# One branch projection multiplied in fp32 from raw weights, without high and low parts

## The edit

The two jobs of branch a (four weight units, 128x1024 each) go by `whole_rows_job`: one fp32 matmul per tile, straight from the raw unit, with the heads in fp32 in `a_tiles`. These four units get no high and no low part, the heads no low part. Slots of the split parts are counted over the units that are still split. The raw buffer of one of the four is loaded again when TensorE has finished with it.

```diff
+WHOLE = [UNIT[u] for name, us in JOB_UNITS if name in ("branch_a0", "branch_a1") for u in us]
+SPLIT_UNITS = [n for n in range(N_UNITS) if n not in WHOLE]
+SPLIT_COUNT = [sum(m not in WHOLE for m in range(n + 1)) for n in range(N_UNITS)]
...
+        a_tiles = bias[:, 0:HALF]
...
-                if raw_before(n) is not None:
+                if raw_before(n) in WHOLE:
+                    sp.wait_ge(S["unit_done"], raw_before(n) + 1)
+                elif raw_before(n) is not None:
                     sp.wait_ge(*lo_ready(raw_before(n)))
...
+            def whole_rows_job(name, tiles):
+
+                units = UNITS_OF[name]
+                buffer_free(name)
+                for i, n in enumerate(units):
+                    pe.wait_ge(*raw_loaded(n))
+                    for kk in range(2):
+                        k = 2 * i + kk
+                        mm = pe.matmul(result(name)[:, 0:HALF], tiles[:, k * P:(k + 1) * P], raw_unit(n)[:, kk * HALF:(kk + 1) * HALF],
+                                       start=k == 0, stop=n == units[-1] and kk == 1)
                     mm.then_inc(S["unit_done"], 1)
...
-            rows_job("branch_a0", o_tile, 0)
-            rows_job("branch_a1", o_tile, 0)
+            whole_rows_job("branch_a0", a_tiles)
+            whole_rows_job("branch_a1", a_tiles)
...
-                if n >= SPLIT:
-                    act.wait_ge(S["unit_done"], n - SPLIT + 1)
-                act.activation(w_hi[:, n % SPLIT], raw_unit(n), ACT.Copy).then_inc(S["hi_ready"], 1)
+                if SPLIT_COUNT[n] > SPLIT:
+                    act.wait_ge(S["unit_done"], SPLIT_UNITS[SPLIT_COUNT[n] - SPLIT - 1] + 1)
+                act.activation(w_hi[:, split_slot(n)], raw_unit(n), ACT.Copy).then_inc(S["hi_ready"], 1)
...
-                    hi(split[0])
+                    if split[0] not in WHOLE:
+                        hi(split[0])
...
-            act.activation(h_hi[:, 0:2, 0:2 * P], result("turn_da")[:, 0:HALF].rearrange("p (a c) -> p a c", a=2), ACT.Identity,
-                           scale=a_da[:, 0:1]).then_inc(S["o_hi_a"], 1)
+            act.activation(a_tiles, result("turn_da")[:, 0:HALF], ACT.Identity, scale=a_da[:, 0:1]
+                           ).then_inc(freed("turn_da")[0], 1)
...
-                    if not lo_on_pool(n):
+                    if not lo_on_pool(n) and n not in WHOLE:
                         lo(n)
...
             gated("b", 0)
-            dve.wait_ge(S["o_hi_a"], 1)
-            stt(out=h_lo[:, 0:2, 0:2 * P], in0=pairs(result("turn_da")[:, 0:HALF]), scalar=a_da[:, 0:1],
-                in1=h_hi[:, 0:2, 0:2 * P].bitcast(F32), op0=ALU.mult, op1=ALU.subtract).then_inc(freed("turn_da")[0], 1)
             gated("b", 1)
             gated("a", 0)
             gated("a", 1)
```

More of the change, by code:

```diff
@@ L120 @@
 for _n in range(N_UNITS):
-    _c[lo_on_pool(_n)] += 1
+    _c[lo_on_pool(_n)] += _n not in WHOLE
     LO_COUNT.append(_c[lo_on_pool(_n)])
@@ L258, in raw_before, with split_slot @@
             return next((m for m in range(n - 1, -1, -1) if RAW_SLOT[m] == RAW_SLOT[n]), None)
+        def split_slot(n):
+            return (SPLIT_COUNT[n] - 1) % SPLIT
         def raw_unit(n):
@@ L362, in lo @@
             def lo(n):
-                pool.wait_ge(S["hi_ready"], n + 1)
-                pool.tensor_tensor(w_lo[:, n % SPLIT], raw_unit(n), w_hi[:, n % SPLIT].bitcast(F32), ALU.subtract
+                pool.wait_ge(S["hi_ready"], SPLIT_COUNT[n])
+                pool.tensor_tensor(w_lo[:, split_slot(n)], raw_unit(n), w_hi[:, split_slot(n)].bitcast(F32), ALU.subtract
                                    ).then_inc(S["lo_pool"], 1)
             for n in range(2, N_UNITS):
-                if lo_on_pool(n):
+                if lo_on_pool(n) and n not in WHOLE:
                     lo(n)
@@ L375, in split_ready @@
             def split_ready(n):
-                pe.wait_ge(S["hi_ready"], n + 1)
+                pe.wait_ge(S["hi_ready"], SPLIT_COUNT[n])
                 pe.wait_ge(*lo_ready(n))
@@ L397, in columns_job @@
                             for a, z in pieces:
-                                mm = pe.matmul(result(name)[:, at + a - start:at + z - start], wt[:, n % SPLIT, w], h[:, k, a:z],
+                                mm = pe.matmul(result(name)[:, at + a - start:at + z - start], wt[:, split_slot(n), w], h[:, k, a:z],
                                                start=k == 0 and t == 0, stop=k == KT - 1 and t == 2)
@@ L416, in rows_job @@
                         for t, (x, wt) in enumerate(((h_hi, w_hi), (h_hi, w_lo), (h_lo, w_hi))):
-                            mm = pe.matmul(result(name)[:, 0:HALF], tile_of(x, k), wt[:, n % SPLIT, w],
+                            mm = pe.matmul(result(name)[:, 0:HALF], tile_of(x, k), wt[:, split_slot(n), w],
                                            start=i == 0 and kk == 0 and t == 0, stop=n == units[-1] and kk == 1 and t == 2)
+                    mm.then_inc(S["unit_done"], 1)
+            def whole_rows_job(name, tiles):
[7 more added lines that the diff above has]
+                                       start=k == 0, stop=n == units[-1] and kk == 1)
                     mm.then_inc(S["unit_done"], 1)
@@ L591, in _ @@
                         mm = pe.matmul(result("swkv")[:, c * 2 * P:(c + 1) * 2 * P], x[:, k, OWN - P + c * P:OWN + c * P],
-                                       wt[:, n % SPLIT, w], start=k == 0 and t == 0, stop=k == KT - 1 and t == 2)
+                                       wt[:, split_slot(n), w], start=k == 0 and t == 0, stop=k == KT - 1 and t == 2)
             mm.then_inc(S["unit_done"], 2)
@@ L729, in values @@
                         for t, (x, wt) in enumerate(((h_hi, w_hi), (h_hi, w_lo), (h_lo, w_hi))):
-                            mm = pe.matmul(result(name)[:, c * HALF:(c + 1) * HALF], x[:, k, blk], wt[:, n % SPLIT, w],
+                            mm = pe.matmul(result(name)[:, c * HALF:(c + 1) * HALF], x[:, k, blk], wt[:, split_slot(n), w],
                                            start=k == 0 and t == 0, stop=k == KT - 1 and t == 2)
@@ L1252, in lo @@
             def lo(n):
-                dve.wait_ge(S["hi_ready"], n + 1)
-                tt(w_lo[:, n % SPLIT], raw_unit(n), w_hi[:, n % SPLIT].bitcast(F32), ALU.subtract
+                dve.wait_ge(S["hi_ready"], SPLIT_COUNT[n])
+                tt(w_lo[:, split_slot(n)], raw_unit(n), w_hi[:, split_slot(n)].bitcast(F32), ALU.subtract
                    ).then_inc(S["lo_dve"], 1)
```

## What the kernel has to compute

```
w_a, w_b, w_c = jnp.split(w_branch[l], [DA_V_WIDTH, DA_V_WIDTH + SW_Q_WIDTH], axis=0)
g_a, g_b, g_c = jnp.split(jax.nn.sigmoid(gate_logits), N_BRANCHES, axis=-1)
merged = g_a * (o_a @ w_a) + g_b * (o_b @ w_b) + g_c * (o_c @ w_c)
x = x + gate_mix * (merged @ w_out[l])
```

## Where the time went without the edit

| | us |
|---|---|
| median of 3 runs (lowest, highest) | 574.13 (573.46, 576.9) |
| the profiled execution's own time | 576.12 |
| its span, slowest cores 3 and 7 | 574.1 |
| its fastest core, 0 | 561.4 |
| TensorE matmul busy | 509.5 (89%) |
| VectorE busy | 413.8 (72%) |
| ScalarE busy | 286.9 (50%) |
| GpSimd busy | 166.3 (29%) |

### Its profile

How to read it: one execution, slowest core, us unless ns; L and a number is a source line. 1 busy time by engine, 2 the same in 40 slices (tenths; PEclk the granted TensorE clock), 3 DMA queues, 4 the chain that set the end, 5 groups by cost and what they waited for, 6 DMA issues and landing times.

```text
span 574.1 us, 7085 instructions; the slowest of 8 cores (561.4 to 574.1 us)
## 1 busy us (share of the span) xinstructions
PE 509.5 (89%) x2738; PEld 416.8 (73%) x2738; DVE 413.8 (72%) x431; ACT 286.9 (50%) x374; POOL 166.3 (29%) x66
## 2 busy tenths in 40 slices
PE   0479949999999999899999999999978788898985
PEld 0457738788888978788888887777857577676764
DVE  2555567848885885947568635379796879999985
ACT  4342332462322415356425467368854677777762
POOL 0000060345361333921311013011000235456553
PEclk9989989799999999999999999999988979999998
DMA  8993175356464452545675117266799758888960
GB/s 244 326 331 104 66 249 183 111 192 211 146 219 147 146 175 82 186 148 174 229 269 177 68 38 222 70 238 244 227 284 358 257 172 289 299 280 306 345 217 37
DMA packets 32145, 115.79 MB, mean 202 GB/s; under 512 B 3568, under 2 KB 4080, under 8 KB 31984
## 3 DMA queue, kind: packets, MB, share of 16 engines
q1 hardware_dynamic: 31104, 111.93, 57.5%
q10 hardware_dynamic: 1008, 3.41, 1.8%
HBM read 114.80 MB, written 0.52 MB: 201 GB/s over the span
## 4 chain that ended last, share of the span: by engine, by line
PE 61%; DVE 23%; DMA 5%; POOL 4%; ACT 3%; issue 2%; SPq 1%; ACTq 0%; DVEq 0%
PE acc L398 22%; PE acc L417 17%; DVE w_lo L1255 10%; PE acc L730 8%; POOL w_lo L365 4%; DMA area<-x_t 2%; DMA ring<-ada_pieces 2%; PE st L498 2%; DMA raw<-w_stream 2%; PE st L441 1%; DVE ring L1752 1%; PE st L763 1%; ACT w_hi L887 1%; DVE ring L1302 1%; PE st L426 1%
## 5 line engine op out<-in xcount | busy, mean ns | idle before, releaser
L365 POOL TENSOR_TENSOR w_lo<-raw,w_hi 128x1024 fp32r<-128x1024 f32 x48 | 127.4, 2668 | 311.1 <-ACT w_hi L887 311.1
L887 ACT ACTIVATE w_hi<-raw 128x1024 fp32r<-128x1024 f32 x100 | 104.6, 1058 | 54.3 <-PE acc L417 21.8
L417 PE MATMUL acc<-w_hi,h_hi 128*128 128x512 f32 x256 | 106.4, 416 | 19.0 <-DVE w_lo L1255 8.2
L417 PE MATMUL acc<-w_hi,h_lo 128*128 128x512 f32 x256 | 102.3, 399 | 0.0
L417 PE MATMUL acc<-w_lo,h_hi 128*128 128x512 f32 x256 | 102.0, 399 | 0.0
L1255 DVE TENSOR_TENSOR w_lo<-raw,w_hi 128x1024 fp32r<-128x1024 f32 x52 | 75.8, 1478 | 29.7 <-ACT w_hi L887 29.4
L398 PE MATMUL acc<-h_hi,w_hi 128*128 128x512 f32 (+1 forms) x240 | 78.5, 404 | 10.7 <-DVE area L1374 7.2
L417 PEld LDWEIGHTS acc<-w_hi,h_hi 128*128 128x128 f32 x256 | 49.5, 193 | 36.1 <-issue 15.3
L398 PE MATMUL acc<-h_lo,w_hi 128*128 128x512 f32 (+1 forms) x240 | 75.4, 391 | 0.0
L398 PE MATMUL acc<-h_hi,w_lo 128*128 128x512 f32 (+1 forms) x240 | 75.3, 390 | 0.0
L398 PEld LDWEIGHTS acc<-h_hi,w_hi 128*128 128x128 f32 x240 | 44.8, 195 | 20.3 <-DVE area L1374 7.8
(11 more groups left out here) (281 smaller groups left out, 738.0 us busy)
## 6 DMA issues: line engine op xcount, KB each, us to landing
raw<-w_stream SPq DMA_DIRECT2D x100, 512.0 KB, 5.2
ring<-ada_pieces SPq DMA_DIRECT2D x32, 512.0 KB, 5.5
area<-w_stream SPq DMA_DIRECT2D x30, 512.0 KB, 5.6
maps<-w_stream SPq DMA_DIRECT2D x16, 512.0 KB, 6.5
area<-x_t SPq DMA_DIRECT2D x8, 512.0 KB, 10.2
ring<-mix_pieces SPq DMA_DIRECT2D x8, 512.0 KB, 13.8
swb<-w_stream SPq DMA_DIRECT2D x8, 512.0 KB, 6.0
raw<-mix_pieces SPq DMA_DIRECT2D x4, 512.0 KB, 13.2
```

The lines of the kernel that those rows point to most:

```text
L365: pool.tensor_tensor(w_lo[:, n % SPLIT], raw_unit(n), w_hi[:, n % SPLIT].bitcast(F32), ALU.subtract).then_inc(S["lo_pool"], 1)
L417: mm = pe.matmul(result(name)[:, 0:HALF], tile_of(x, k), wt[:, n % SPLIT, w], start=i == 0 and kk == 0 and t == 0, stop=n == units[-1] and ...
L887: act.activation(w_hi[:, n % SPLIT], raw_unit(n), ACT.Copy).then_inc(S["hi_ready"], 1)
```

## Expected

VectorE was taken to bound the kernel up to the output projection; 5.3 us leave it, then TensorE takes over. Gains of 2.0 us (core 3) and 1.2 us (core 7) gave 1.6 us: 572.5 us, range 570.0 to 575.0 us.

## On the chip

Faster: a run takes 0.57% less time than it did.

The changed kernel took 571.83 us in the median of 9 runs against 574.38 us for the kernel before; the ratio is 0.9943 (95% interval 0.9925 to 0.9962). The ratios leave out executions in which the cores of one die ran at a lower clock (one of the 9, and six of the 35 of the kernel before in the second comparison), and the medians count them.

What follows compares the result with a forecast made beforehand.

Steps and rivals of the forecast that it cites:

- VectorE bounds the stretch, and 5.3 us of its work leave it: Up to the output projection VectorE bounds the kernel; four low parts and the heads' low part leave it, 5.3 us.
- The price of fp32: Branch a on TensorE: eight fp32 products at some 0.89 us, 7.1 us, in place of 24 fp32r products, 5.6 us.
- 2.0 us gained on core 3, of 5.3: Core 3: the output projection starts at 437.3 instead of 439.3 us, 2.0 us gained of the 5.3.
- TensorE takes over the chain: Before the output projection TensorE sets the chain: branch b's second half 2.8 us, branch a 7.1, turn and spread rows 2.4.
- 1.2 us gained on core 7: Core 7, half of branch b at 4.62 us: the output projection starts at 438.1 instead of 439.3 us.
- The way to the other side: Four units' raw buffers come free late; if the MLP needs the loads behind, gain lost, 2.5 us on top, 576.6 us.

Runs made afterwards that it cites:

- the second comparison: The changed kernel, no edit, timed again beside the kernel before and other experiments: 572.78 against 575.81 us, ratio 0.9954 (0.9933 to 0.9975).

## Review

### Why the prediction was right in direction and range, and where it was off

**The main cause.** The kernel went from 574.38 to 571.83 us because VectorE lost work that TensorE waited for. In the kernel before, from the first gated product of branch b to the start of the output projection, VectorE was never free: it made a low part of every weight unit and gated each result, and TensorE waited for it. The change takes four low parts (1.14 us each) and the heads' low part (0.75 us) out of that stretch. The stage that holds this stretch (from VectorE's reduction of the heads' squares to the first low part of the merged rows) fell from 24.6 to 22.6 us on the cores whose clock held; outside it only one core gained clearly, 1.5 us in the output projection, where its clock had been low. With high and low parts made again but not used, the fp32 products kept, the stage was back at 24.0 to 24.1 us on four cores (25.5 to 25.7 on the other four, at a lower clock), and the ratio to the kernel before at 1.0 (0.9975 to 1.0026). The 0.6 us by which the four stayed under 24.6 fit the heads' low part, the one piece of VectorE's work that was not put back. With the high parts alone made again it stayed at 22.6 or 22.7 us. So the gain is VectorE's low parts, and not the fp32 products, ScalarE's high parts, or the slots.

**VectorE bounds the stretch, and 5.3 us of its work leave it.** Right: its busy time fell by 5.4 us on the whole page.

**The price of fp32.** Forecast as 7.1 us for branch a's eight products, measured as 2 x 3.45 = 6.9 us at a granted clock of 1.00; the 24 products they replace took about 5.6 us. The Trainium skill, "FP8 and Floating Point Precision", section "TensorE Precision Notes", says that true fp32 takes four passes through the array; the trace agrees, with 0.86 us for an fp32 product of 512 columns, 3.7 times the 0.23 us of an fp32r one.

**2.0 us gained on core 3, of 5.3.** Right in size, 24.6 to 22.6 us. The remaining 3.3 us were not lost behind the stage: 3.1 of them are VectorE time that now lies idle while TensorE works, 2.5 us before branch b's second gated product and 0.6 us before branch a's first.

**TensorE takes over the chain.** The forecast had TensorE alone from the second half of branch b to the output projection. Right only for the first part, up to branch a's first half. Behind branch a's first gated product it is VectorE again, with two low parts of the output projection (2.27 us) in front of the last one; TensorE was done 0.3 us sooner. That the 2.0 us came out all the same is luck in part: the two engines happened to end within 0.3 us of each other. The test was to multiply branch a in fp32r again, 24 products of high parts alone, so that TensorE had its old 5.6 us and VectorE still no low part: if TensorE alone set the end, 1.3 us had to come back, and 0.7 us did on five of eight cores. The other three waited for a weight.

**1.2 us gained on core 7: the mis-sized term.** The sum kept the 4.62 us for the half of branch b that this core had at a low clock. That time was treated as a property of the core, and it came from TensorE's pause ahead of it, which the change shortens from 2.28 to 1.14 us; the twelve products then took 3.0 us on all 16 cores of two profiles. With one VectorE operation added to the changed kernel, which makes the pause 2.28 us again, they took 4.4 to 4.6 us on five of eight cores; with the pause of the kernel before filled with TensorE work they took 3.0 us on all eight. The pause of 1.85 us ahead of the output projection shrank too, to 0.8 us on core 7, and behind it the clock held, worth 1.5 us more there. So the cores that had been slow gained 2.4 to 2.9 us in the stage (core 7, with its late weight, 2.4, and 3.9 with the output projection), and the whole gain was 2.55 us between the medians where 1.6 was forecast (2.1 us by the mean of cores in the second measurement). Some of the first 2.55 us is scatter of the slowest core's head, which the experiments can't divide further.

**The way to the other side.** The forecast named the raw buffers of the four units, which are loaded again only when TensorE is done, as what could undo the gain. They do come free later. The load into the last of them was issued, on core 3, 7.0 us after branch b's first gated product before (432.56 - 425.57) and 10.6 us after it in the changed kernel (431.02 - 420.43). As that product itself starts 1.14 us sooner, this is the delay of 2.5 us that was forecast. No loss is seen from it: the output projection took 18.2 us and the rest 115.2 us, as before, in the second profile. Weights did arrive late on single cores, but those were loads issued ahead of these (at 417.87 us on core 7 of the changed kernel).

### What to carry to other kernels

Price a change at the engine that ends last in its stretch, and then redo the chain with the work gone: of 5.3 us taken from that engine only 2.0 were gained, because TensorE then set most of the chain, and at its end a pair of low parts of the next job stood in the way again. When work that TensorE waits for is shortened, look at what the clock does behind the pause: a pause that is cut from 2.28 to 1.14 us can be worth more than its length, here 1.3 to 1.6 us more on the cores whose clock had fallen. For a kernel timed by its slowest core, compare the same stretch on every core; here that resolved 0.1 us where the ratios had intervals of 2 us and more.

### What the runs showed of the hardware

A pause of about 2 us is enough to lose TensorE's full clock on some cores and not on others, in the same program. Cores of the profiles whose products ran at the lower level behind a pause:

| TensorE's pause ahead of branch b's second half | cores with the clock down behind it |
|---|---|
| 2.28 us (kernel before; high and low parts made again; one VectorE operation added to the changed kernel) | 3 + 4 + 5 of 24 |
| 1.14 us (changed kernel, two profiles; high parts made again; branch a in fp32r from high parts) | 0 of 32 |
| 0.49 us (kernel before, pause filled with fp32 products) | 0 of 8 |

The added operation lengthens the pause by VectorE work, the filling shortens it by TensorE work, and the clock followed both ways. Where it fell, twelve products took 4.3 to 4.6 us in place of 3.0. Another pause in the same eight profiles, some 30 us earlier and ahead of attention products that read `ybuf`, differs in length from core to core: behind 2.0 us or more of it the clock fell on 9 of 13 cores (granted clock 0.50 from 393.00 to 396.40 us on core 2 of the kernel before), and behind 0.4 to 1.9 us on none of 21. The longest that kept the full clock was 2.9 us. The Trainium skill, "TensorE: Matmul & The Clock Gate", in its part on the clock gate, says that the gate follows how busy the array has been recently and knows two levels, 1.2 and 2.4 GHz; the trace agrees, with products 0.43 us apart behind such a pause (429.10 and 429.53 us on core 2 of the kernel with the added operation) and 0.23 us apart elsewhere. Which cores fall isn't explained by these runs.

Filling one pause did not do away with the loss: behind the next pause, of 1.85 us, the clock fell on 4 of 8 cores, where it had fallen on 1 of 8 before. With 8 cores each, that difference isn't settled.
